# Down weights of a mixture-of-experts layer issued from ACT's DMA queue, gate and up weights from SyncE's

### What does this kernel compute?

```python
def moe_ffn(h, router_w, router_b, w_gu, b_gu, w_dn, b_dn):
    ...
    def expert_block(args):
        xb, e = args
        gu = xb @ w_gu[e] + b_gu[e]
        gate = jnp.minimum(gu[:, :D_EXPERT], SWIGLU_LIMIT)
        up = jnp.clip(gu[:, D_EXPERT:], -SWIGLU_LIMIT, SWIGLU_LIMIT)
        act = gate * jax.nn.sigmoid(SWIGLU_ALPHA * gate) * (up + 1.0)
        return act @ w_dn[e] + b_dn[e]
    ys = lax.map(expert_block, (xs, block_e)).reshape(R, D)
    ys = ys * row_gate[:, None].astype(ys.dtype)
    out = jax.ops.segment_sum(ys, row_tok, num_segments=N + 1)[:N]
    return out.reshape(bsz, L, D)
```

### Which lines change?

SyncE's loop keeps u0 to u3. ACT issues u4 and u5 on its own queue, at the head of each pair's work: it waits for the slot of u4 (used by u5 of the pair before), issues u4, waits for the slot of u5 (used by u0 of this pair), issues u5, and goes on with the pair's copies. The sizes, the ring, the semaphores and the four pieces of the last unit stay.

```diff
--- before.py
+++ after.py
@@ -436,10 +436,10 @@
                     sync.dma_start(col_w, cols[:, V_PW:V_END]).then_inc(s.ld_col, 16)
                 sync.dma_start(r3(wts(n), k), src).then_inc(loaded[n], 16)
 
-            def stream(r, t, p, last=False):
-
-
-                for u in range(PAIR_UNITS):
+            def stream(r, t, p):
+
+
+                for u in range(4):
                     n = PAIR_UNITS * p + u
                     sync.wait_ge(s.unit_used, base_units(r, t) + n + 1)
                     if p == 0:
@@ -451,25 +451,14 @@
                             sync.wait_ge(s.xo_full, 8)
                         elif u == 3:
                             sync.wait_ge(s.front_used, 6)
-                        elif u == 4:
-                            sync.wait_ge(s.front_used, 7)
-                    if u < 4:
-                        src = w_gu[bass.ds(t * (4 * TURN) + (4 * p + u), 1), :, :]
-                    else:
-                        src = w_dn[bass.ds(t * (2 * TURN) + (2 * p + u - 4), 1), :, :]
-                    src = src.rearrange("e p f -> p (e f)")
-                    if last and u == 5:
-                        for i, (k0, k1) in enumerate(PIECES):
-                            sync.dma_start(slot(n)[:, D * k0:D * k1], src[:, D * k0:D * k1]).then_inc(
-                                s.last_piece[i] if i < 3 else landed[n % RING], 16)
-                    else:
-                        sync.dma_start(slot(n), src).then_inc(landed[n % RING], 16)
+                    src = w_gu[bass.ds(t * (4 * TURN) + (4 * p + u), 1), :, :].rearrange("e p f -> p (e f)")
+                    sync.dma_start(slot(n), src).then_inc(landed[n % RING], 16)
 
             def all_pairs(r):
                 with sync.Fori(0, LOOPS) as t:
                     for p in range(TURN):
                         stream(r, t, p)
-                stream(r, LOOPS, 0, True)
+                stream(r, LOOPS, 0)
 
             all_pairs(0)
             sync.wait_ge(s.flag_ready, 1)
@@ -711,8 +700,25 @@
             act.wait_ge(s.shifted, 1)
             A(at(rt, 512, 64), at(rt, 448, 64), ACT.Exp).then_inc(s.exped, 1)
 
+            def down_units(r, t, p, last):
+
+
+                for u in range(4, PAIR_UNITS):
+                    n = PAIR_UNITS * p + u
+                    act.wait_ge(s.unit_used, base_units(r, t) + n + 1)
+                    if p == 0 and u == 4:
+                        act.wait_ge(s.front_used, 7)
+                    src = w_dn[bass.ds(t * (2 * TURN) + (2 * p + u - 4), 1), :, :].rearrange("e p f -> p (e f)")
+                    if last and u == 5:
+                        for i, (k0, k1) in enumerate(PIECES):
+                            act.dma_start(slot(n)[:, D * k0:D * k1], src[:, D * k0:D * k1]).then_inc(
+                                s.last_piece[i] if i < 3 else landed[n % RING], 16)
+                    else:
+                        act.dma_start(slot(n), src).then_inc(landed[n % RING], 16)
+
             def experts(r, t, p, last=False):
                 T = number(r, t, p)
+                down_units(r, t, p, last)
                 act.wait_ge(s.t_full, 3 * T + 1)
                 A(scat_t, ps[:, 6, 0:TOK], ACT.Copy).then_inc(s.t_free, 1)
```

### What did one profiled run look like?

How to read it: one execution, slowest core, us unless ns; L and a number is a source line. 1 busy time by engine, 2 the same in 40 slices (tenths; PEclk the granted TensorE clock), 3 DMA queues, 4 the chain that set the end, 5 groups by cost and what they waited for, 6 DMA issues and landing times. The chain is left out here.

```text
span 1050.0 us, 12954 instructions
## 1 busy us (share of the span) xinstructions
PE 980.4 (93%) x5476; PEld 405.5 (39%) x5476; DVE 276.0 (26%) x591; ACT 121.3 (12%) x213; POOL 49.7 (5%) x38
## 2 busy tenths in 40 slices
PE   8999999999999998999979999889989999989996
PEld 6876534343434332432424333323424332423322
DVE  6874413131212221212222122212222131221122
ACT  3334300000000000101000000001000000000003
POOL 1960000000000000000000000000000000000000
PEclk9999999999999998999999999989999999999999
DMA  9549789999999999999999999999999999999992
GB/s 358 197 167 423 316 338 424 434 433 426 436 428 433 433 425 433 431 430 429 433 431 430 429 435 433 428 429 434 428 434 428 434 433 425 436 428 431 433 405 80
DMA packets 21113, 421.79 MB, mean 402 GB/s; under 512 B 2432, under 2 KB 2560, under 8 KB 8512
## 3 DMA queue, kind: packets, MB, share of 16 engines
q1 hardware_dynamic: 19472, 417.59, 93.1%
q10 hardware_dynamic: 1280, 1.77, 0.5%
q0 software_dynamic: 304, 1.57, 0.4%
HBM read 418.70 MB, written 1.05 MB: 400 GB/s over the span
## 5 line engine op out<-in xcount | busy, mean ns | idle before, releaser
L1450 PE MATMUL ps<-ring,arena 128*64 128x512 f32 x2048 | 456.9, 602 | 19.5 <-DMA ring<-w_gu 19.4
L1450 PEld LDWEIGHTS ps<-ring,arena 128*64 128x64 f32 x2048 | 144.3, 138 | 310.9 <-issue 287.3
L1467 PE MATMUL ps<-ring,arena 128*64 128x512 f32 x1024 | 230.3, 597 | 13.5 <-DMA ring<-w_dn 13.4
L1103 DVE TENSOR_SCALAR arena<-ps 128x512 f32<-128x512 f32 x32 | 22.1, 691 | 459.9 <-PE ps L1450 459.9
L1467 PEld LDWEIGHTS ps<-ring,arena 128*64 128x64 f32 x1024 | 70.7, 137 | 149.7 <-issue 142.9
L1100 DVE COPY arena<-ps 64x512 f32<-64x512 f32 x32 | 22.2, 694 | 197.0 <-PE ps L1467 197.0
L1537 PE MATMUL ps<-arena 128*128 128x512 f32 x128 | 59.1, 605 | 13.9 <-DVE arena L1100 13.9
L1437 PEld LDWEIGHTS ps<-arena,xn 128*128 128x128 f32 x512 | 58.4, 192 | 13.4 <-issue 13.4
L1437 PE MATMUL ps<-arena,xn 128*128 128x128 f32 x512 | 61.4, 278 | 0.9 <-DVE arena L1131 0.9
L1121 DVE TENSOR_TENSOR acc<-ps,acc 128x512 f32<-128x512 f32 x64 | 44.3, 692 | 28.5 <-PE ps L1537 28.5
L567 POOL TENSOR_TENSOR xn<-acc,arena 128x512 f32<-128x512 f32 x2 | 2.5, 1274 | 944.7 <-DVE acc L1121 944.7
(11 more groups left out here) (255 smaller groups left out, 468.2 us busy)
## 6 DMA issues: line engine op xcount, KB each, us to landing
ring<-w_gu SPq DMA_DIRECT2D x64, 4096.0 KB, 39.3
ring<-w_dn SPq DMA_DIRECT2D x31, 4096.0 KB, 36.4
ring<-w_in SPq DMA_DIRECT2D x5, 1024.0 KB, 16.3
ring<-w_out SPq DMA_DIRECT2D x4, 1024.0 KB, 17.0
ring<-w_dn SPq DMA_DIRECT2D x2, 1536.0 KB, 32.2
ring<-w_in SPq DMA_DIRECT2D x2, 512.0 KB, 5.3
ring<-w_glu SPq DMA_DIRECT2D x1, 1024.0 KB, 17.7
xn<-x_tok POOLq DMA_DIRECT2D x1, 1024.0 KB, 5.4
```

The source lines that it names most:

```text
L1103: TS(gsb, ps[:, 2 + 2 * i, :], LIMIT, None, ALU.min).then_inc(s.g_ready, 1)
L1450: last = mm(ps[64 * h:64 * h + 64, 2 + 2 * e + b, :], xtg[:, k, 64 * e:64 * e + 64], r3(slot(n), 4)[:, k % 4, FE * b + 512 * h:FE * b + 51 ...
L1467: last = mm(ps[64 * h:64 * h + 64, Y_BANK[e], :], act_t[e][:, (kf % 4) * P + (kf // 4) * 64:(kf % 4) * P + (kf // 4) * 64 + 64], r3(slot(n ...
```

### What were the times without the change?

| what | value |
|---|---|
| median of 3 executions (lowest, highest) | 1052.59 us (1052.13, 1052.67) |
| the profiled execution: time, span | 1052.21 us, 1050.0 us |
| TensorE matmul busy | 980.4 us, 93% of the span |
| ACT busy | 121.3 us, 12% |
| TensorE idle until a gate/up unit landed, a down unit landed | 19.4 us, 13.4 us |
| weights' queue (q1): share of 16 DMA engines' span | 93.1% |
| a gate/up unit, a down unit: median from issue to landing | 39.3 us, 36.4 us |

### What happened to the run time?

Change in run time: +0.94%.

| | before | after |
|---|---|---|
| median | 1052.36 us (1052.12 to 1052.67, 4 executions) | 1062.26 us (1061.52 to 1064.56, 4 executions) |
| profiled execution: time, span | 1052.21 us, 1050.0 us | 1062.23 us, 1060.0 us |
| TensorE idle until a gate/up unit landed | 19.4 us | 32.1 us |
| TensorE idle until a down unit landed | 13.4 us | 0 |
| gate/up matmuls busy (2048) | 456.9 us | 466.9 us |

The ratio after to before is 1.0094, with a 95% interval of 1.0082 to 1.0106: 0.9% slower. The last weight byte is read from the records of single packets, the waits and the matmul time from the groups of the page, the last row from the timeline.

What follows compares the result with a forecast made beforehand. The prediction took the full DMA engines (431 GB/s) to bound the loop, with the loss in the last pair: 24 us of TensorE work from u3 on, less 6.2, gives 17.8 us, so 1070 us, range 1054 to 1079.

Steps and rivals of the forecast that it cites:

- the DMA engines bound the loop, and a second queue adds no rate: Expert loop: DMA share 1.00 at 431 GB/s, 58.4 us a pair against TensorE's 54; two queues move no more.
- the later first down issue costs nothing: At the start: ACT's first down issue at 120.5 us instead of 113.5, landed well before the next slot frees at 136.
- the queues are served half and half: SyncE's and ACT's queues: served side by side, half each, so u4 and u5 take bandwidth from u2 and u3.
- the last pair pays, because its own u3 comes late: Last pair: 16 us of gate/up work queued at its start, u3 lands 32 us in, 3.5 us before the last byte.
- the sum: End of the last pair: 24 us of work owed from u3, less 6.2, gives 17.8 us more, so 1070 us.

### Why the kernel became 0.9% slower, and what the prediction had right

**The main cause.** A pair's weights are six units, four of gate/up (u0 to u3) and two of down weights (u4, u5), used in this order. Two queues do not move them faster, and they deliver them out of the order of use. Down units land early and hold slots of the ring of five (10.6 to 22.7 us for u4 in pairs 6 to 15, where it was 0.0 to 1.1 us), while u3, needed first, comes late. TensorE therefore runs behind the stream of weights, 10.3 to 16.3 us later than before the change in each of pairs 3 to 14. While the stream lasts this costs nothing, as the DMA engines are full either way; when it ends, TensorE owes more. In both kernels the last byte of the weights lands just before 1030 us (1029.7 before, 1029.5 after), but from there TensorE still needed 6.7 us for the last unit in the kernel before (until 1036.4) and 16.9 us in the changed kernel (until 1046.4). The difference, 10.2 us, less the 0.2 us by which the last byte came earlier, is the change of the span (1050.0 to 1060.0 us).

**It is the order, and the lag at the end of the stream, by experiment.** With the change kept in the first ten pairs and the order of use restored in the last six, the kernel took 1052.05 us, as before the change (ratio 0.9996, 0.9987 to 1.0006), although those ten pairs still waited 27.4 us for gate/up units; in the profiled execution TensorE was 18.6 us late at the end of the tenth pair (1.9 us of it from the start of that execution) and, with the units in order again, caught up by about 4 us a pair until only that 1.9 us was left. With only the last pair's two down units moved to ACT's queue it took 1068.48 us: 16.1 us for 2 of 32 units. With only the last pair put back in order it took 1061.48 us, so the order within the last pair was not where the changed kernel lost its time; the lag with which it reached that pair was.

**Step: the DMA engines bound the loop, and a second queue adds no rate. Right.** The middle ran at 430 to 434 GB/s after the change and at 431 before, at a DMA share of 1.0 in both. The Trainium skill, "DMA: Bandwidth & Descriptors", section "Issuing engines are not separate DMA queues", says that transfers from all issuing engines run on the same 16 DMA engines and interleave; the trace agrees with it: in 3 us bins of the last pair one queue alone moved 415 to 448 GB/s, and the two together 397 to 448 until SyncE's ran empty.

**Step: the later first down issue costs nothing. Right.** ACT issued it at 119.3 us instead of 113.5, TensorE was through with the first pair at 176.9 us instead of 177.3, and the last byte of all came at the same time within 0.2 us. In the last pair too ACT was there in time: u4 went out at 995.33 us, 0.25 us after TensorE let its slot go.

**Step: the queues are served half and half. Right, about.** In the last pair SyncE's queue fell from 437 to 251 GB/s when ACT's got its first unit, with 164 to 197 GB/s for ACT's, and over the first 15 us in which both had work the shares were about even on the sum (1092 to 1049, the rates of five 3 us bins), with single bins between 251 to 164 and 164 to 273. With only the last pair's down units moved, the first 18 us gave 1203 to 1399. The Trainium skill, "DMA: Bandwidth & Descriptors", section "Queues, rings and completion order", says that each DMA engine takes turns between the queues that hold work for it, packet by packet. By that rule two queues with packets of one size get about half each, and the sums measured here agree with it.

**Step: the last pair pays, because its own u3 comes late. Wrong in its mechanism.** The prediction took it that at the start of a pair 16 us of gate/up work stand queued, so that u3 lands 32 us into the last pair and TensorE waits for it there. The last pair had 4.75 MB of gate/up units left to load when it began, 11 us of work at 431 GB/s; u3 landed after 26.0 us, and TensorE, which came to it 1.4 us later, did not wait. The waits for u3 came in lumps ahead of that: 7.8, 9.4, 4.8, 3.0, 2.5 and 4.0 us in six of the 16 pairs (and twice 0.3), and none in the last.

What the last pair inherited was a late start: TensorE let go of the slot for its u4 at 995.1 us against 980.8, 14.3 us later. It then ran without a wait for weights, 51.3 us from there to the end of u5, where before the change it took 55.6 us with 2.4 us of such waits and 1.7 us of slow clock. 14.3 - 4.3 is the 10.0 us measured. The experiment agrees: with only the last pair put back in order its u3 landed 12.9 us before TensorE came to it, and the kernel still took 1061.48 us. The step as the prediction told it, a last pair that begins on time and pays for its own u3, holds where only that pair's down units were moved (1068.48 us, with waits of 5.2, 5.4 and 4.3 us in the pair).

**Step: the sum. Too high, for two reasons.** The terms were 24 us of work from u3 on, u3 landing 3.5 us before the last byte, and 6.2 us from the last byte to the end of u5 before the change (measured: 6.7). The 24 us was right (1046.4 - 1022.5 = 23.9). But the sum took 24 - 6.2 = 17.8 us and left out the 3.5 us that it had itself named; with it, the forecast would have been 24 - 3.5 - 6.2 = 14.3 us, or 1067 us. The second is a size: TensorE took u3 7.1 us ahead of the last byte (1022.48 against 1029.54), not 3.5. With the measured terms, 23.9 - 7.1 - 6.7 = 10.1 us. The 1070 us forecast was therefore 7.7 us too high; the range, 1054 to 1079, held 1062.26 us. That is in part luck: what TensorE owes behind the last byte sets the time whatever has made it late, so a time in the range doesn't bear out the late u3 of the last pair.

**The slow clock, at most a part.** The gate/up matmuls took 10.0 us more in all (466.9 against 456.9 us), which equals the loss and invites the wrong reading. With the change kept in the first ten pairs alone the matmuls behind the four waits of these pairs took 8.3 us more than at full clock, and the time was as before the change. Only what TensorE loses after its last wait must stay in the time. In the changed kernel that is the group right behind the last wait, 10.02 us in place of 7.09 at a granted clock of 0.70: 2.9 us of the 10.0 us at most, by this trace. How much of it would come back at full clock no run shows; u3 of the last pair landed only 1.4 us before TensorE took it, so a TensorE 2.9 us earlier would have met a wait there. The slow stretch stands behind a wait that the order of arrival caused, so it is no second cause beside the order.

**What stays open.** That the waits come in lumps is measured; why is only argued, and not shown: with half the rate for u3, 1 us more of backlog at a pair's start makes the wait about 2 us longer, so a long wait in one pair leaves the next ones too little backlog to wait at all. How late TensorE stands at the last pair then hangs on where the last lump fell. The executions of the kernel with only the last pair restored, which ranged from 1056.6 to 1064.0 us, fit this, but no run varied the phase by itself.

### What carries over to other kernels?

Here the stream that fills the ring was saturated, and a second queue added no rate; it changed the order of arrival, and the units that are needed last held slots and bandwidth. In the middle of the stream such a change shows as waits that cost no time by themselves; look at when the last byte lands and how much work the consumer owes from there, which here grew from 6.7 to 16.9 us. A lag of that kind can be worked off if the consumer is faster than the stream and a few steps are left in the order of use: here it fell by about 4 us a pair, and some 17 us were gone after five pairs.

### What did the runs show that was not expected?

Moving 2 of 32 units cost more (16.1 us) than moving all 32 (9.9 us). With only the last pair's down units moved, SyncE's queue was full when that pair began, and TensorE waited for u1, u2 and u3 (5.2, 5.4 and 4.3 us); with the change in every pair only 4.75 MB of gate/up units were left to load at that point, and it waited for none of them.

The stream does not stop at once. Windows of 1 us of the kernel after show the rate falling from 397 to 102 GB/s between 1023 and 1029 us, with the DMA share falling likewise, so the 16 engines run out of weights one after another. The last piece's 16 landing records lie between 1024.8 and 1030.0 us, 5 us apart (the last of them is recorded 0.4 us behind the last byte itself):

```profile
1023.00:1024.00 1.00, 1.00 (x8) 0.39 (x6) 0.00 (x0) 0.18 (x1) 0.00 (x0) 1.00 0.97 397
...
1025.00:1026.00 1.00, 1.00 (x8) 0.33 (x6) 0.00 (x0) 0.00 (x0) 0.00 (x0) 1.00 0.55 217
...
1028.00:1029.00 1.00, 1.00 (x8) 0.29 (x4) 0.00 (x0) 0.00 (x0) 0.00 (x0) 1.00 0.25 102
```
